# Linear attention: the decode output products moved into the middle of the step, in two halves, into another PSUM bank

### What does this kernel compute?

```python
# one decode token: the state is read as it came, decayed, updated and multiplied by q
def _gla_recurrent(q, k, v, lg, s0):
    def step(S, inp):
        qt, kt, vt, lt = inp
        S = S * jnp.exp(lt)[..., None] + jnp.einsum('bhk,bhv->bhkv', kt, vt)
        return S, jnp.einsum('bhk,bhkv->bhv', qt, S)
...
# prompt: chunks
def _gla_chunk_step(S, inp):
    q, k, v, lg = inp
    Bc = jnp.cumsum(lg, axis=-2)
    ...
    o = (jnp.einsum('bhcd,bhde->bhce', q * jnp.exp(Bc), S)
         + jnp.einsum('bhij,bhje->bhie', attn, v))
    bl = Bc[:, :, -1]
    S = (S * jnp.exp(bl)[..., None]
         + jnp.einsum('bhcd,bhce->bhde', k * jnp.exp(bl[:, :, None] - Bc), v))
    return S, o
...
o_b = rmsnorm(o_b, onorm_b) * jax.nn.silu(rb.astype(f32).reshape(bsz, t, HB, DVB))
```

### Which lines change?

`pe_decq` is split into two parts of two heads each. The first follows the first half of the state update, the second follows the second half, with the step's first gate projection between them. Its products go to bank 0, so they wait for the reader of the last gate row (`b_ez`), and the next gate row waits for the copy of the decode output (`b_od`). `act_decq` moves between the first exponential of the step's first gate and the rest of that gate. VectorE makes the second half of `gtmp` ahead of the second gate of the step rather than behind it.

```diff
--- before.py
+++ after.py
@@ -1537,6 +1537,8 @@
             c0, n = TILES[t]
             if t:
                 pe.wait_ge(b_ez, t)
+            if t >= 3:
+                pe.wait_ge(b_od, t - 2)
             mm(PB[0][0:n, 0:512], lrbT[0:17, c0:c0 + n], wgk[0:17, :]).then_inc(b_z, 1)
 
         def pe_sums(t):
@@ -1553,7 +1555,7 @@
             n = TILES[t][1]
             pe.wait_ge(b_khT, t + 1)
             if t >= 3:
-                pe.wait_ge(b_od, t - 2)
+                pe.wait_ge(b_tm, 2 * (t - 2))
             for h in range(4):
                 i = tr(pbf(1)[0:n, h * 128:(h + 1) * 128], khT[:, h, 0:n], ident_b[:, :])
             i.then_inc(b_kT, 1)
@@ -1608,23 +1610,23 @@
                 pe.wait_ge(b_kh, min(b + 3, 17))
             else:
                 pe.wait_ge(b_tm, 2 * b + 1)
-            if b and half == 0:
-                pe.wait_ge(b_od, b)
             if b == 0:
                 pe.wait_ge(v_a, 1)
                 pe.wait_ge(v_d, 1)
             mm(PB[1][:, :], ident_b[0:16, b:b + 1].broadcast_to([16, 128]), vdec[0:16, half * 512:(half + 1) * 512]).then_inc(b_vb, 1)
 
-        def pe_decq(b):
+        def pe_decq(b, part):
             s = b % 2
-            pe.wait_ge(b_tm, 2 * b + 2)
-            pe.wait_ge(ld_G[s], 16 * (b // 2 + 1))
-            if b == 0:
-                pe.wait_ge(b_gq, 1)
-            for h in range(4):
+            if part == 0:
+                pe.wait_ge(ld_G[s], 16 * (b // 2 + 1))
+                pe.wait_ge(b_ez, min(b + 3, 17))
+                if b == 0:
+                    pe.wait_ge(b_gq, 1)
+            for h in (2 * part, 2 * part + 1):
                 for half in range(2):
-                    i = mm(PB[1][:, 2 * h + half:2 * h + half + 1], Sg[s][:, h, half * 128:(half + 1) * 128], gq[:, h, b:b + 1])
-            i.then_inc(b_qs, 1)
+                    i = mm(PB[0][:, 2 * h + half:2 * h + half + 1], Sg[s][:, h, half * 128:(half + 1) * 128], gq[:, h, b:b + 1])
+            if part:
+                i.then_inc(b_qs, 1)
 
         def pe_fill(f):
             i = fill_no[f]
@@ -1671,9 +1673,13 @@
                 if rec:
                     pe_o(R)
                     pe_khv(R, 0)
+                if dec:
+                    pe_decq(b, 0)
                 pe_gate(step, 0)
                 if rec:
                     pe_khv(R, 1)
+                if dec:
+                    pe_decq(b, 1)
                 if prep:
                     if Q == 0:
                         pe.wait_ge(b_ad, 1)
@@ -1691,8 +1697,7 @@
                 pe_gate(step, 2)
                 if rec:
                     pe_oTb(R)
-                if dec:
-                    pe_decq(b)
+            pe.wait_ge(b_tm, 32)
             pe.wait_ge(b_fi, 1)
             pe.wait_ge(b_od, 16)
             mm(PB[0][:, 0:64], ones_f[:, :], gfin[:, 0, 0:64])
@@ -1772,7 +1777,7 @@
 
         def act_decq(b):
             act.wait_ge(b_qs, b + 1)
-            af(odecb[:, :, b], PB[1][:, 0:8], AF.Copy).then_inc(b_od, 1)
+            af(odecb[:, :, b], PB[0][:, 0:8], AF.Copy).then_inc(b_od, 1)
 
         def act_v(t):
             n = TILES[t][1]
@@ -1783,21 +1788,29 @@
                 act.wait_ge(b_kv, 2 * (t - 1))
             af(dst[0:n, 0:512], fill_bank(f)[0:n, 0:512], AF.Copy).then_inc(v_a, 1)
 
-        def act_gate(i):
+        def act_gate_exp(i):
             n = SLABS[gate_units[i][2]][1]
             e = fE[i % 2][:, 0:n]
             act.wait_ge(f_p, fill_no[("g", i)] + 1)
             if i >= 2:
                 act.wait_ge(f_o, i - 1)
             af(e, fill_bank(("g", i))[:, 0:n], AF.Exp, scale=-1.0).then_inc(f_e, 1)
+
+        def act_gate_sig(i):
+            e = fE[i % 2][:, 0:SLABS[gate_units[i][2]][1]]
             act.wait_ge(f_e, i + 1)
             af(e, e, AF.Ln, bias=eps_col[:, 2:3]).then_inc(f_l, 1)
             act.wait_ge(f_l, i + 1)
             af(e, e, AF.Exp, scale=-1.0).then_inc(f_s, 1)
 
-        def act_gate_at(step, place):
-            if (step, place) in gates_at:
-                act_gate(gates_at[(step, place)])
+        def act_gate_at(step, place, b=-1):
+            i = gates_at.get((step, place))
+            if i is not None:
+                act_gate_exp(i)
+            if b >= 0:
+                act_decq(b)
+            if i is not None:
+                act_gate_sig(i)
 
         def act_gla():
             act.wait_ge(b_pd, 1)
@@ -1818,7 +1831,7 @@
                     act_v(Q)
                 if rec:
                     act_norm_ob(R)
-                act_gate_at(step, 0)
+                act_gate_at(step, 0, b)
                 if prep:
                     act_khat(Q)
                 if first:
@@ -1829,14 +1842,13 @@
                 act_gate_at(step, 2)
                 if rec:
                     act_oTb(R)
-                if dec:
-                    act_decq(b)
             act.wait_ge(b_pf, 2)
             af(gfin[:, 1, 0:64], PB[0][:, 0:64], AF.Ln, scale=1.0 / 256, bias=eps_col[:, 0:1]).then_inc(b_ad, 1)
             act.wait_ge(b_ad, 4)
             af(gfin[:, 1, 0:64], gfin[:, 1, 0:64], AF.Exp, scale=-0.5).then_inc(b_ad, 1)
             for i in rest_units:
-                act_gate(i)
+                act_gate_exp(i)
+                act_gate_sig(i)
 
 
         def dve_S_b(t, half):
@@ -1946,9 +1958,9 @@
                     dve_decv(b, 0)
                 if rec:
                     dve_onb(R)
-                dve_gate_at(step, 1)
                 if dec:
                     dve_decv(b, 1)
+                dve_gate_at(step, 1)
                 dve_gate_at(step, 2)
             dve_gate_o(rest_units[0] - 1)
```

### Where does the old version spend its time?

How to read it: one execution, slowest core, us unless ns; L and a number is a source line. 1 busy time by engine, 2 the same in 40 slices (tenths; PEclk the granted TensorE clock), 3 DMA queues, 4 the chain that set the end, 5 groups by cost and what they waited for, 6 DMA issues and landing times.

```text
span 1742.8 us, 28961 instructions; the slowest of 8 cores (1718.9 to 1742.8 us)
## 1 busy us (share of the span) xinstructions
PE 1497.8 (86%) x9231; PEld 851.0 (49%) x9262; DVE 1030.2 (59%) x1628; ACT 828.1 (48%) x1918; POOL 343.2 (20%) x294
## 2 busy tenths in 40 slices
PE   1877837887888679999988999999899999999997
PEld 0533324555555435555555555555454554554553
DVE  2776674766667626676665323333467665665668
ACT  3477734665555547777765323333432230230235
POOL 0010014444444202222232112211200000100000
PEclk9898868997999778888887999999999999999999
DMA  8600022002011521214127912211782413312314
GB/s 192 116 1 1 0 36 42 26 26 50 26 25 38 81 59 38 60 50 97 49 61 122 165 40 79 70 34 56 154 237 33 53 19 42 49 24 38 43 24 195
DMA packets 94257, 111.24 MB, mean 64 GB/s; under 512 B 6354, under 2 KB 77522, under 8 KB 94042
## 3 DMA queue, kind: packets, MB, share of 16 engines
q0 software_dynamic: 44768, 37.28, 15.7%
q1 hardware_dynamic: 47528, 71.27, 14.0%
q10 hardware_dynamic: 1816, 0.85, 0.3%
HBM read 115.62 MB, written 31.04 MB: 84 GB/s over the span
## 4 chain that ended last, share of the span: by engine, by line
PE 54%; DVE 5%; issue 3%; ACT 2%; DMA 1%; DVEq 0%; POOL 0%; ACTq 0%; POOLq 0%; SPq 0%
PE pb L114 53%; DVE gtmp L123 1%; DMA wsl<-w_ffn_in 1%; DVE onb L131 1%; PE pb L117 1%; ACT L120 1%; DVE obT L123 1%; DVE fw L123 0%; ACT fE L120 0%; DVE cvf L131 0%; ACT jk L120 0%; DVE xr L123 0%; DMA y_p<-preF 0%; ACT sA L120 0%; DVE oaT L123 0%
## 5 line engine op out<-in xcount | busy, mean ns | idle before, releaser
L114 PE MATMUL pb<-hT,wsl 128*128 128x416 bf16 x2240 | 408.7, 345 | 25.3 <-ACT pre L120 23.4
L114 PEld LDWEIGHTS pb<-hT,wsl 128*128 128x128 bf16 x2240 | 220.6, 99 | 209.7 <-issue 42.5
L120 ACT ACTIVATE preF<-pb 128x416 f32<-128x416 f32 x110 | 56.4, 522 | 277.6 <-PE pb L114 277.4
L114 PE MATMUL pb<-wsl,aT 128*128 128x512 bf16 (+1 forms) x733 | 161.5, 379 | 1.8 <-DVE aT L123 0.8
L123 DVE TENSOR_TENSOR x<-x,pb 128x512 f32<-128x512 f32 (+1 forms) x136 | 93.2, 686 | 55.6 <-PE pb L114 54.2
L114 PEld LDWEIGHTS pb<-wsl,aT 128*128 128x128 bf16 (+1 forms) x748 | 72.2, 98 | 90.7 <-issue 5.1
L123 DVE TENSOR_TENSOR aT<-gu,pb 128x416 bf16<-128x416 bf16 x110 | 61.9, 585 | 89.4 <-PE pb L114 53.4
L131 DVE SCALAR_TENSOR_TENSOR cvf<-preF,pw,cvf 128x2064 f32<-128x2064 f32 x44 | 104.2, 2369 | 4.6
L131 DVE SCALAR_TENSOR_TENSOR cv<-pre,pq,cv 128x2064 f32<-128x2064 f32 x36 | 85.3, 2368 | 3.8
L1533 POOL TENSOR_TENSOR Sgn<-Sgn,gtmp 128x1024 f32<-128x1024 f32 x16 | 37.9, 2369 | 242.3 <-DVE gtmp L123 242.3
L114 PE MATMUL pb<-wv,hT 128*128 128x512 bf16 (+1 forms) x272 | 83.0, 460 | 3.0 <-issue 2.8
(11 more groups left out here) (310 smaller groups left out, 2959.9 us busy)
## 6 DMA issues: line engine op xcount, KB each, us to landing
wsl<-w_ffn_in POOLq DMA_DIRECT2D x22, 512.0 KB, 9.4
x1d<-xr SPq DMA_DIRECT2D x20, 416.0 KB
xst<-xp SPq DMA_DIRECT2D x16, 512.0 KB, 11.1
Sg<-sg SPq DMA_DIRECT2D x16, 512.0 KB, 5.8
ng_s<-Sgn SPq DMA_DIRECT2D x16, 512.0 KB, 4.6
x<-x1d SPq DMA_DIRECT2D x16, 512.0 KB, 17.6
y_p<-preF SPq DMA_DIRECT2D x15, 512.0 KB, 2.6
xr<-xp SPq DMA_DIRECT2D x18, 416.0 KB
```

The source lines that it names most:

```text
L114: return pe.matmul(out, lhsT=lhsT, rhs=rhs, start=first, stop=last)
L120: return act.activation(out=out, in_=in_, func=func, **kw)
```

### How long did it take before?

| | before |
|---|---|
| time, median of 3 runs | 1742.42 us (1740.48 to 1745.44) |
| the profiled execution | 1745.52 us, span 1742.8 us on the slowest core |
| spans of the 8 cores | 1718.9 to 1742.8 us |
| TensorE (PE) busy | 1497.8 us, 86% |
| VectorE (DVE) busy | 1030.2 us, 59% |
| ScalarE (ACT) busy | 828.1 us, 48% |
| GpSimd (POOL) busy | 343.2 us, 20% |
| mean granted clock of TensorE, core 6 | 0.924 |
| copies of the decode output, first to last | 16, starting 675.5 to 942.7 us |
| chain of waits that ended last | PE 54% of the span |

### Faster or slower?

The edit cost 2.6% of the run time.

The changed kernel took 1789.98 us (median of 4 runs, 1785.16 to 1937.58) against 1743.26 us before. The ratio is 1.026, with a 95% interval of 1.023 to 1.0289: slower by 46.7 us. The forecast was 1725 us.

A forecast was written before the change was run, and what follows sets the result against it. The prediction took TensorE, busy over nine tenths of the linear-attention stage, as the bound: up to 15 us of wait plus 37 us of clock, at most 52; likeliest 1.1 us per step, 17.5 us, giving 1725 us, range 1705 to 1745.

The forecast's parts named there:

- The wait for gtmp at the step's end goes: End of each linear-attention step: TensorE's 0.94 us idle ahead of the decode products is removed, up to 15 us over sixteen steps.
- Split products no longer pull the clock down, most of 37 us back: TensorE's next-step products run at half speed behind the thin stretch: 2.3 us lost per step, 37 us in all, recoverable by splitting.
- a pause of TensorE by itself can lower the clock: Ahead of the decode, 1.7 us idle out of 2 us was followed by a clock of 0.50; a caution against the full gain.
- working nearly without a pause for 6.66 us at the head of the step: ScalarE waits 1.95 us for the sums, then works 6.66 us up to the gate's exponential; a reason for less gain.
- VectorE's earlier gtmp costs 0.7 us: VectorE's second half of gtmp, made earlier, puts back the gate products by about 0.7 us.
- TensorE waits 1 us for the copy of the decode output in the shared bank: Ahead of the gate-row product sharing the bank, TensorE waits about 1 us per step for ScalarE's exponential and decode-output copy.
- The way to the other side: Second part, transposes and copy wait form a nearly 3 us thin stretch; mid-step clock falls, about 1754 us; slower 0.13.

### Why was the prediction wrong?

The main cause of the 46.7 us: two pieces of the new order each bring a wait of TensorE into the step, and next to these waits its clock falls. Per step, 1.7 us of the 3.18 us that were added are idle time and 1.5 us are the lower clock. VectorE's early gtmp let GpSimd's addition start just ahead of a gate multiply that ScalarE waits for: the multiply took 2.60 us in place of 0.58 us, and TensorE stood idle for 2.26 us. Putting VectorE's order back alone took the kernel from 1790 to 1762 us. The second part of the decode products came right behind TensorE's wait for the state update: with this part moved ahead as well, the kernel took 1722 us. With both mended it is 68 us faster than the change, and 19 us faster than before.

- **The wait for gtmp at the step's end goes: right.** It went (0.94 us a step before, 0.2 us once in the stretch after). With the products back at the end of the step, VectorE's order put back and only the new PSUM bank kept, the kernel took 1725.2 us, 16 us faster than before. The good part of the change was the bank, not the place. That 1725 us was also the forecast for the whole change is chance.
- **Split products no longer pull the clock down, most of 37 us back: the step that failed.** The clock between the decode copies fell from 0.873 to 0.824, and in one step of the slowest core it lay at 0.50 for over 10 us. The prediction took the length of the one-column products as what pulls the clock down, and not the idle time beside them. In the kernel before, sixteen of them behind 0.94 us of idle time were followed by a fall of the clock in 108 of 108 cases. With both parts in one piece again in the middle of the step, VectorE's order put back and no idle time ahead of them, it was 0 of 94, and the mean clock was 0.943: splitting was not what helps. The change took away one idle time at the products and put two others beside them. What idle time and thin products each add is not fully separated: idle time with other products behind it was followed by a fall in about half of the cases (53 of 94 with VectorE's new order alone). The prediction's remark that a pause of TensorE by itself can lower the clock was thus right, but no part of its sum used it.
- **Time won for TensorE was taken as time won for the step.** In the kernel before, the products that need the state update reached it just as it was ready. Once TensorE came sooner it waited: 2.04 us with VectorE's order put back. ScalarE and VectorE take about 5 us from the first copy of the sums to the state update (4.9 us before, 5.1 us with the order put back), and ScalarE comes to that copy only when it is done with the step before. The prediction read ScalarE as working nearly without a pause for 6.66 us at the head of the step; the trace has 0.92 and 0.54 us of idle time in it, both spent waiting for TensorE:

```profile
789.01 0.60 ACT L120 ACTIVATE vr<-pb 128x512 bf16<-128x512 f32 x1 [0.92 <-PE pb L114]
...
790.14 0.38 ACT L120 ACTIVATE jkb<-pb 128x256 bf16<-128x256 f32 x1 [0.54 <-PE pb L114]
```

- **VectorE's earlier gtmp costs 0.7 us: sized as a delay, not as a collision.** It cost ScalarE up to 3.2 us. With VectorE's new order alone on the kernel before, the clock rose to 0.922 and the step still grew from 17.81 to 18.35 us, 16 us for the kernel. With GpSimd's addition held back until the multiply was done, and the order kept, the changed kernel took 1758.74 us, no more than with the order put back (1761.68 us). The trace before had the warning: there the same kind of multiply took 2.25 us beside GpSimd's addition, but it was one that nobody waited for soon.
- **TensorE waits 1 us for the copy of the decode output in the shared bank: wrong place.** It waited at most 0.2 us there, 0.5 us in all over 240 us of the stage.
- **The way to the other side** (a thin stretch in the middle of the step pulls the clock down, 1754 us) was right in kind and got a chance of only 0.13. It named the wait for the copy; the waits that did it were those for ScalarE's eviction and VectorE's state update, and the loss was four times the 12 us that it gave.

### What carries over to other kernels?

Before a small operation is moved on one engine, ask whom it releases and what that one then runs beside: here the second half of gtmp was moved ahead of two gate operations of VectorE (1.0 us in the trace before), which released GpSimd's addition that much sooner, into the one multiply that ScalarE was waiting for. And place thin products (one column, large weights) by what stands beside them: ahead of a wait they fill it; behind a wait the clock fell in 98 of 99 cases with VectorE's order put back, and the dense products that followed took up to twice their time (3.58 us in place of 1.90 us). A wait removed is worth its length only up to the next engine's chain; read how long the others need from the same point first.

### What did the runs show of the hardware?

- The collision of VectorE with GpSimd acts on the whole operation: multiplies of 128x416 with both inputs in SBUF took at most 0.593 us alone and up to 2.60 us beside an addition of GpSimd of 2.36 us, and the one shown ended 0.44 us behind it.
- Sixteen one-column fp32 products (some 1.9 us) were followed by a fall of TensorE's clock in 12 of 290 cases with no idle time ahead of them (three kernels), and in 108 of 108 cases behind 0.94 us of it.
- The clock fell behind idle times as short as 1.2 to 1.3 us (medians) in 86 of 177 cases in which no one-column products stood behind them.
- The mean clock and the time can part: with VectorE's order alone the clock between the decode copies was 0.922 at 1757.53 us, with the bank alone 0.921 at 1725.2 us.
